# Sixteen extra passes on h ahead of each of 15 gate tiles of the first FFN

## The chip, the core and the metric

The kernel runs on one core of a Trainium2 chip. The metric is the time of one execution on the device in microseconds (us); a stated time is the median of several executions. TensorE multiplies: for each pass it loads up to 128 columns of one operand (a row LDWEIGHTS of the profile, engine PEld) and then streams the columns of the other one through them (a row MATMUL, engine PE), and the result goes to one of eight PSUM banks of 128 partitions and 512 float32 each.

## The reference

Two blocks in sequence, each with two layers, work on one sequence of 512 positions and width 1024. A layer of the first block is a mixer (retention, two convolution branches, gates) and an FFN; a layer of the second block is a mixer alone. The change touches the FFN of the first layer:

```
h = rmsnorm(x, norm_ffn_pre[l])                      # 512 x 1024
up = causal_dwconv(h @ w_up[l], ffn_conv_w[l])       # 512 x 5632, three taps
gate, val = jnp.split(up, 2, axis=-1)                # 512 x 2816 each
f = (jax.nn.silu(gate) * val) @ w_down[l]            # 512 x 1024
x = x + rmsnorm(f, norm_ffn_post[l])
```

## The kernel before

All data are float32. A product is made of three passes: each operand is split into a high part (rounded to the type that the kernel calls F32R, `fp32r` in the rows) and a low part (the rest), and `three` sums high by high, low by high and high by low into one bank. Activations stand transposed: `h` holds 16 tiles of 128 partitions by 512 positions, R(0) to R(7) the high parts of the eight slices of width, R(8) to R(15) the low parts. All sixteen lie side by side in one view of 16 x 512 columns.

Weights come in chunks of 128 x 1024 float32 by DMA from the queue of SyncE into one of four `raw` slots. ScalarE rounds a chunk to its high part `wh` (L957), VectorE subtracts to get the low part `wl` (L1417); these two rings have four slots each.

`ffn(L)` walks over j = 0 to 21 and makes two tiles for each j: `upg{j}` (gate) and `upv{j}` (value). A tile is one weight chunk, one PSUM bank and 24 passes (8 slices of width, three passes each): a pass loads 128 columns of the weights and streams the 512 columns of a slice of h. The first four tiles (j = 0 and 1) are made earlier, in halves of 256 columns, while h is still being finished (`early_first`, `early_second`). Every `mm` is one line (L500), so all these passes have that line in the profile. `tile` first waits for the chunk's two parts, then takes the next bank in turn and waits until its last reader has let it go, then issues the 24 passes; the last of them signals the readers. The queue of TensorE is the written order, and nothing reorders tiles.

Behind a tile, ScalarE (L1183) and VectorE (L1748) take the three taps of the convolution out of the bank, ScalarE makes the sigmoid (L1189), GpSimd (L2132) and VectorE (L1756) the products, and ScalarE and VectorE (L1032, L1427) split the result into high and low parts for the second product of the FFN, which starts when all 44 tiles are made.

Other passes of this kernel that the prediction looks at: products of the type float32 without a split (`f,f` in the rows, in the retention and attention parts), and two small kinds: one that loads 128 columns and streams a single one (`ct,f` with 128x1, in `columns`), and one that streams 128 columns through one column of numbers loaded 128 times (`ct,sm`, in `rows`). Products of the type float32 take two records each.

Of the kernel before, what the change touches and what calls it, by code (L numbers as in the profile page):

```python
# [7 lines left out]
F32R = mybir.dt.float32r  # L8
# [4 lines left out]
P = 128  # L13
S = 512
# [153 lines left out]
NAME = {name: c for c, (name, _) in enumerate(CHUNKS)}  # L168
# [46 lines left out]
def at(*event):  # L215

    return Signal.value.get(event, (None, 0))
# [107 lines left out]

LAYER = {1: 0, 2: 0, 3: 1, 4: 1, 5: 2, 6: 3}
FFN = (2, 4)
ROWS_T = {B: (24, (28, 29), (30, 31), 60) for B in (0, 1, 3)}  # L330
# [30 lines left out]
def build(nc, x_in, wst, vec, cst, tab, gmb, gains_in, out):  # L361
    ctx = ExitStack()
    with ctx:
# [19 lines left out]
        half = sm[:, 144:160]  # L383
        views = {}

        def view(kind, dt, col, n):
            name = f"{kind}{col}_{n}"
            if name not in views:
                views[name] = nc.alloc_sbuf_tensor_at(name, [P, n], dt, offset=base + 4 * col)[:, :]
            return views[name]  # L390
# [4 lines left out]
        def R(i):  # L395

            return view("h", F32R, 0, 16 * S)[:, i * S:(i + 1) * S] if i < 16 else view("r", F32R, i * S, S)
# [82 lines left out]
        banks = Banks()  # L480
# [6 lines left out]
        def tensor(e, w):  # L487
            def take(key, hold=False):
                b, before = banks.take(key, hold)
                if before is not None:  # L490
                    w.wait_ge(*at("free", before))
                return ps[:, b, :]
# [6 lines left out]
            def mm(o, a, b, start, stop):  # L499
                return e.matmul(o, a, b, start=start, stop=stop, skip_group_check=True)  # L500

            def three(o, ah, al, bh, bl, start, stop):
                mm(o, ah, bh, start, False)
                mm(o, ah, bl, False, False)
                return mm(o, al, bh, False, stop)

            def weights(name):
                c = NAME[name]
                w.wait_ge(*at("hi", c))
                w.wait_ge(*at("lo", c))  # L510
                return split_at(c)

            def group(o, h, l, cols, xs, start=True, stop=True):
                for i, (c, (xh, xl)) in enumerate(zip(cols, xs)):
                    last = three(o, h[:, c:c + P], l[:, c:c + P], xh, xl, start and i == 0, stop and i == len(cols) - 1)
                return last

            def tile(name, xs, hold=False):
                slot(name)
                h, l = weights(name)  # L520
                o = take(name, hold)
                group(o, h, l, [k * P for k in range(len(xs))], xs).then_inc(
                    *group_done.up(("done", name), ("closed", NAME[name])))

            def slot(name):
                for step in BESIDE.get(NAME[name], ()):
                    small_step(*step)
# [80 lines left out]
            def rows_by(B, t, n, ks, xs, h, l, cols, last_k, closes=None):  # L608

                ts = slice(t * P, (t + 1) * P)  # L610
                for k, c in zip(ks, cols):
                    last = three(bank(("y", B, t, n)), xs[k][0][:, ts], xs[k][1][:, ts], h[:, c:c + S], l[:, c:c + S],
                                 k == 0, k == last_k)
                ends = (("done", ("y", B, t, n)),) if ks[-1] == last_k else ()
                ends += (("closed", NAME[closes]),) if closes else ()
                if ends:
                    last.then_inc(*group_done.up(*ends))

            def wo(B, xs, ts, c, n):
                name = f"{LAYER[B]}/wo{c}{n}"  # L620
                h, l = weights(name)
                for t in ts:
                    for k in (2 * c, 2 * c + 1):
                        w.wait_ge(*at("m_lo", LAYER[B], k))
                    rows_by(B, t, n, (2 * c, 2 * c + 1), xs, h, l, (0, S), 7, name if t == 3 else None)

            def dn(B, xs, ts, k):
                name = f"{LAYER[B]}/dn{ts[0] // 2}_{k}"
                h, l = weights(name)
                w.wait_ge(*at("f_lo", LAYER[B], k))  # L630
                for t in ts:
                    for n in range(2):
                        rows_by(B, t, n, (k,), xs, h, l, (n * S,), NF - 1, name if n and t == ts[-1] and ts != (2,) else None)
# [45 lines left out]
            def gate_proj(L, b, g, p, ys, ready, first=0, kind="one"):  # L679

                xs = pair(0, 8, 8)
                if first == 0:
                    tile(f"{L}/gate{g}_0", xs)
# [31 lines left out]
            def mixer1(L):  # L715
                xs = pair(0, 8, 8)
                for j in range(4):
                    for nm in ("ca", "cb"):
                        if f"{L}/{nm}{j}" not in EARLY[2 * L]:
                            tile(f"{L}/{nm}{j}", xs)  # L720
# [222 lines left out]
        def scalar(e, w):  # L943
# [97 lines left out]
            def boundary(B):  # L1041
                L = LAYER[B]
                e0 = NAME[EARLY[B][0]] if B < 6 else len(CHUNKS)
                if B in FFN:
                    for k in range(NF):
                        slot(f"{L}/dn0_{k}")
                    for k in range(NF):
                        cut(min(NAME[f"{L}/dn1_{k}"] + LA, e0 - 1))
                        if k == ROWS_AT["y"]:
                            squares(B, 0, "y")  # L1050
                            squares(B, 1, "y")
                        for t in range(2):
                            if k == ROWS_AT[f"new{t}"] + 1:
                                squares(B, t, "x")
                            if k == ROWS_AT[f"lo{t}"]:
                                h_hi(B, t)
                    squares(B, 2, "y")
                    cut(e0 + 2)
                    squares(B, 3, "y")
                    squares(B, 2, "x")  # L1060
                    cut(e0 + 3)
                    squares(B, 3, "x")
                    h_hi(B, 2)
                    h_hi(B, 3)
                    cut(e0 + 5)
                    return
                for c, n in WO:
                    cut(min(NAME[f"{L}/wo{c}{n}"] + LA, e0))
                squares(B, 0, "y")
                squares(B, 1, "y")  # L1070
                if B < 6:
                    squares(B, 0, "x")
                    squares(B, 1, "x")
                squares(B, 2, "y")
                if B == 6:
                    squares(B, 3, "y")
                    return
                h_hi(B, 0)
                cut(e0 + 1)
                squares(B, 2, "x")  # L1080
                h_hi(B, 1)
                cut(e0 + 3)
                squares(B, 3, "y")
                h_hi(B, 2)
                squares(B, 3, "x")
                h_hi(B, 3)
                cut(e0 + 5)
# [319 lines left out]
        def vector(e, w):  # L1407
# [155 lines left out]
            def boundary(B):  # L1563
                L = LAYER[B]
                e0 = NAME[EARLY[B][0]] if B < 6 else len(CHUNKS)
# [608 lines left out]
        def sync(e, w):  # L2174
# [41 lines left out]
            w.wait_ge(s_out, 32 * NT)  # L2216

        programs = ((tensor, nc.tensor), (scalar, nc.scalar), (vector, nc.vector), (gpsimd, nc.gpsimd), (sync, nc.sync))
        for program, _ in programs:
            program(Dry(), DryWaits())  # L2220
# [117 lines left out]
```

## Time and profile before

| | before |
|---|---|
| time, median of 2 runs | 3191.09 us (3190.63 to 3191.54) |
| time of the profiled execution | 3190.44 us |
| its span, first to last instruction | 3189.1 us |
| outside the span | 1.3 us |
| TensorE busy (PE) | 3169.5 us, 99% of the span |
| VectorE, ScalarE, GpSimd busy | 1835.7, 1243.9, 396.0 us |
| mean granted TensorE clock | 0.999 of full speed |

PE counts matmul passes, PEld the loads of columns, which overlap the passes before them. A pass in the profile lasts from its first column to the end of its results, so a row's duration is longer than the distance from one pass to the next; the distance is read from start times.

### The profile page before, as it was taken

The numbers are of one execution on the slowest core, as the hardware profiler recorded it, in microseconds if no ns is written. First come the engines' busy times: TensorE is split into PE (matmuls) and PEld (weight loads), VectorE is DVE, ScalarE is ACT, GpSimd is POOL, SyncE is SP. The second block draws the span as 40 slices with busy tenths as digits, with TensorE's granted clock in tenths as the row PEclk, the third lists the DMA queues.
The fourth block names the chain that finished last, engine by engine and source line by source line (L and its number), as shares of the span: only waits on it lengthen the run. The fifth ranks groups of instructions, "written<-read, shape, count | busy, mean of one in ns | idle before, by whom it ended". The sixth has DMA issues, their size and how long they took to land.

```text
span 3189.1 us, 37007 instructions
## 1 busy us (share of the span) xinstructions
PE 3169.5 (99%) x14964; PEld 2654.6 (83%) x14964; DVE 1835.7 (58%) x2469; ACT 1243.9 (39%) x1866; POOL 396.0 (12%) x293
## 2 busy tenths in 40 slices
PE   8999999999999999999999999999999999999999
PEld 7888888888888888888888888888888888888887
DVE  6875456665687545656557543447545754345744
ACT  3332334344333233434445422236534442224642
POOL 0201212210020121211011000110012000011001
PEclk9999999999999999999999999999999999999999
DMA  4322223235442222323532222222232132222222
GB/s 167 116 99 93 99 93 112 94 132 188 139 125 93 99 93 100 106 97 119 194 125 78 97 99 87 97 86 98 97 122 87 67 104 94 86 99 95 92 94 101
DMA packets 100232, 339.71 MB, mean 107 GB/s; under 512 B 12288, under 2 KB 12544, under 8 KB 99296
## 3 DMA queue, kind: packets, MB, share of 16 engines
q1 hardware_dynamic: 96736, 322.76, 29.8%
q0 software_dynamic: 3184, 14.06, 1.3%
q8 instruction: 120, 1.97, 0.3%
q10 hardware_dynamic: 144, 0.52, 0.1%
q14 instruction: 48, 0.39, 0.0%
HBM read 326.29 MB, written 2.10 MB: 103 GB/s over the span
## 4 chain that ended last, share of the span: by engine, by line
PE 97%; DVE 1%; issue 1%; ACT 0%; DMA 0%; POOL 0%; POOLq 0%
PE ps L500 96%; PE ps L605 1%; PE ps L844 0%; DVE r L1427 0%; DVE wl L1417 0%; DMA X<-x_in 0%; POOL sm L2020 0%; ACT f L1265 0%; DVE h L1560 0%; DVE sm L1853 0%; PE ps L555 0%; DVE f L1553 0%; DVE f L1803 0%; DVE f L1863 0%; DVE r L1835 0%
## 5 line engine op out<-in xcount | busy, mean ns | idle before, releaser
L500 PE MATMUL ps<-h,wh 128*128 128x512 f32 (+1 forms) x5824 | 1702.5, 376 | 2.2 <-DVE h L1560 1.8
L500 PEld LDWEIGHTS ps<-h,wh 128*128 128x128 f32 x5824 | 1066.8, 189 | 199.3 <-issue 4.6
L500 PE MATMUL ps<-h,wl 128*128 128x512 f32 (+1 forms) x2912 | 1093.2, 375 | 0.0
L1417 DVE TENSOR_TENSOR wl<-raw,wh 128x1024 fp32r<-128x1024 f32 (+3 forms) x596 | 751.8, 1272 | 319.6 <-ACT wh L957 318.7
L957 ACT CAST wh<-raw 128x1024 fp32r<-128x1024 f32 (+3 forms) x596 | 595.9, 1008 | 720.1 <-PE ps L500 718.3
L500 PEld LDWEIGHTS ps<-h,wl 128*128 128x128 f32 x2912 | 548.7, 188 | 98.8
L500 PE MATMUL ps<-r,wh 128*128 128x512 f32 x1632 | 503.8, 390 | 0.0
L500 PEld LDWEIGHTS ps<-r,wh 128*128 128x128 f32 x1632 | 305.2, 188 | 62.7
L500 PE MATMUL ps<-r,wl 128*128 128x512 f32 x816 | 317.5, 389 | 0.0
L1032 ACT CAST r<-f 128x512 fp32r<-128x512 f32 x186 | 114.6, 620 | 511.9 <-DVE f L1756 148.5
L500 PE MATMUL ps<-wh,r 128*128 128x512 f32 x960 | 302.6, 390 | 0.3
L1646 DVE TENSOR_TENSOR f<-f,ps 128x512 f32<-128x512 f32 x96 | 65.9, 687 | 385.1 <-PE ps L500 384.9
L1427 DVE TENSOR_TENSOR r<-f,r 128x512 fp32r<-128x512 f32 (+1 forms) x212 | 150.6, 715 | 117.1 <-ACT r L1032 115.8
L500 PEld LDWEIGHTS ps<-wh,r 128*128 128x128 f32 x960 | 180.2, 188 | 39.2 <-ACT r L957 1.9
L2107 POOL TENSOR_TENSOR f<-f,f 128x512 f32<-128x512 f32 x64 | 114.6, 1790 | 771.2 <-DVE f L1646 771.2
L500 PE MATMUL ps<-wl,r 128*128 128x512 f32 x480 | 186.8, 389 | 0.0
L500 PE MATMUL ps<-r,r 128*128 128x512 f32 (+3 forms) x864 | 180.6, 361 | 0.0
L500 PEld LDWEIGHTS ps<-r,wl 128*128 128x128 f32 x816 | 153.2, 188 | 32.0
L1748 DVE SCALAR_TENSOR_TENSOR f<-ps,vt,f 128x511 f32<-128x511 f32 (+1 forms) x176 | 131.4, 747 | 80.6 <-ACT f L1183 77.5
L1440 DVE SCALAR_TENSOR_TENSOR f<-f,vt,f 128x511 f32<-128x511 f32 (+26 forms) x240 | 175.3, 781 | 0.6
L500 PEld LDWEIGHTS ps<-r,r 128*128 128x128 f32 x864 | 146.7, 188 | 21.6
L2132 POOL TENSOR_TENSOR f<-f,f 128x512 f32<-128x512 f32 x44 | 92.4, 2101 | 388.0 <-DVE f L1748 388.0
(152 smaller groups left out, 2085.9 us busy)
## 6 DMA issues: line engine op xcount, KB each, us to landing
raw<-wst SPq DMA_DIRECT2D x544, 512.0 KB, 3.3
raw<-wst SPq DMA_DIRECT2D x48, 320.0 KB, 2.8
f<-gains POOLq DMA_DIRECT2D x6, 1024.0 KB, 5.2
raw<-wst SPq DMA_DIRECT2D x16, 384.0 KB, 3.0
f<-f SPq DMA_DIRECT2D x72, 64.0 KB, 2.0
f<-tab POOLq DMA_DIRECT2D x16, 256.0 KB, 5.0
r<-r SPq DMA_DIRECT2D x32, 128.0 KB, 2.3
X<-x_in SPq DMA_DIRECT2D x4, 512.0 KB, 8.4
```

The costliest lines, as they stand in the source:

```text
L500: return e.matmul(o, a, b, start=start, stop=stop, skip_group_check=True)
L605: last = e.transpose(o[:, i * P:(i + 1) * P], F(H[a])[:, i * P:(i + 1) * P], ident)
L957: e.copy(h[:, 0:WIDTH[c]], raw[:, c % NRAW, 0:WIDTH[c]]).then_inc(*hi_cut.up(("hi", c)))
L1032: e.copy(r, f).then_inc(*act_hi.up(event))
L1417: e.tensor_tensor(l[:, 0:WIDTH[c]], raw[:, c % NRAW, 0:WIDTH[c]], h[:, 0:WIDTH[c]].bitcast(F32), ALU.subtract).then_inc(*lo_cut.up(("lo", c)))
L1427: e.tensor_tensor(lo, f, hi.bitcast(F32), ALU.subtract).then_inc(*dve_lo.up(event))
L1440: e.scalar_tensor_tensor(out=C, in0=F(16 + j)[:, 0:S - s], scalar=vec1(L, "cfw", 31 * j + i)[:, 0:1], in1=C, op0=ALU.mult, op1=ALU.add).th ...
L1646: e.tensor_tensor(F(M + j) if begins else q, q, bank(key), ALU.mult).then_inc(*dve_tile.up(("free", key), *events))
L1748: e.scalar_tensor_tensor(out=q[:, s:S], in0=bank(key)[:, 0:S - s], scalar=vec1(L, "fcw", 3 * (22 * m + j) + 2 - s)[:, 0:1], in1=q[:, s:S], ...
L2107: e.tensor_tensor(F(M + j), F(M + j), gate_at(L, b, j), ALU.add).then_inc(*pool_sum.up(*events))
L2132: e.tensor_tensor(F(t + 1), F(t), F(t + 1), ALU.mult).then_inc(*pool_tile.up(("f_prod", L, j)))
```

## The change

A table `PROBES` names 15 gate tiles, `0/upg4` to `0/upg18`, all of the first layer's FFN, and gives each a kind. In `tile`, after the bank is taken and before the tile's own 24 passes, `probe` issues 16 passes into the same bank. Each of them starts and ends an accumulation of its own, and the tile's first pass overwrites the bank, so nothing of them is used. They load columns of R(1) (or of all of h) and stream columns of R(0) (or of all of h):

| tile | kind | columns loaded | columns streamed |
|---|---|---|---|
| upg4, 5, 6 | load 128, 64, 32 | 128, 64, 32 adjacent | 512 adjacent |
| upg7 | load one | one column, 128 times | 512 adjacent |
| upg8 | stream one | 128 adjacent | one column, 512 times |
| upg9 | load 32, runs of 16 | 32 adjacent | 512 in runs of 16, in turn from 2 halves; the bank is written in the same order |
| upg10 | load 32, runs of 32 | 32 adjacent | 512 in runs of 32, in turn from 4 quarters; the bank likewise |
| upg11, 12 | load 32, banks 32, 64 | 32 adjacent | 256: the first 16 of every 32, or of every 64 |
| upg13 | banks 64 | 128 adjacent | 256: the first 16 of every 64 |
| upg14 | stream every second | 128 adjacent | 512: every second one |
| upg15, 16 | load every 4, 64 | 128: every fourth, every 64th | 512 adjacent |
| upg17 | load 32, half | 32 adjacent | 256 adjacent |
| upg18 | load 32, stream one | 32 adjacent | one column, 512 times |

```
+PROBES = {NAME[f"0/upg{4 + _n}"]: _p for _n, _p in enumerate((
+    ("load", 128), ("load", 64), ("load", 32), ("load one", 128), ("stream one", 512), ("load 32, runs", 16, 2),
+    ("load 32, runs", 32, 4), ("load 32, banks", 32), ("load 32, banks", 64), ("banks", 64), ("stream every second",),
+    ("load every", 4), ("load every", 64), ("load 32, half",), ("load 32, stream one",)))}
...
                 o = take(name, hold)
+                if NAME[name] in PROBES:
+                    probe(o, *PROBES[NAME[name]])
                 group(o, h, l, [k * P for k in range(len(xs))], xs).then_inc(
                     *group_done.up(("done", name), ("closed", NAME[name])))
+
+            def probe(o, kind, *n):
+
+                m = 32 if "load 32" in kind else n[0] if kind == "load" else P
+                a, b, hs = R(1)[:, 0:m], R(0), view("h", F32R, 0, 16 * S)
+                if kind == "load one":
+                    a = R(1)[:, 0:1].to_broadcast([P, P])
+                if "stream one" in kind:
+                    b = R(0)[:, 0:1].to_broadcast([P, S])
+                if "runs" in kind:
+                    o, b = (x.rearrange("p (u c e) -> p c u e", u=n[1], e=n[0]) for x in (o, b))
+                if "banks" in kind:
+                    o, b = o[:, 0:256], hs[:, 0:256 * n[0] // 16].rearrange("p (c e) -> p c e", e=n[0])[:, :, 0:16]
+                    o = o.rearrange("p (c e) -> p c e", e=16)
+                if "half" in kind:
+                    o, b = o[:, 0:256], R(0)[:, 0:256]
+                if kind == "stream every second":
+                    b = hs[:, 0:2 * S].rearrange("p (c two) -> p c two", two=2)[:, :, 0]
+                if kind == "load every":
+                    a = hs[:, 0:n[0] * P].rearrange("p (c n) -> p c n", n=n[0])[:, :, 0]
+                for _ in range(16):
+                    mm(o[0:m], a, b, True, True)
```

## Rows read from the trace of the kernel before

**Rows 1.** The page: span, busy time, granted clock by slice, the last chain.

```profile
span 3189.1 us, 37007 instructions
PE 3169.5 (99%) x14964; PEld 2654.6 (83%) x14964; DVE 1835.7 (58%) x2469; ACT 1243.9 (39%) x1866; POOL 396.0 (12%) x293
PEclk9999999999999999999999999999999999999999
PE 97%; DVE 1%; issue 1%; ACT 0%; DMA 0%; POOL 0%; POOLq 0%
```

**Rows 2.** Windows: the tiles upg2 to upv21; then a stretch of 256-column passes.

```profile
core 0: us, PE busy (x) PEld busy (x) DVE busy (x) ACT busy (x) POOL busy (x), PEclk, DMA share, GB/s
481.00:698.50 217.50, 217.50 (x961) 180.09 (x960) 137.10 (x169) 88.49 (x124) 44.07 (x21) 1.00 0.29 101
466.60:480.90 14.30, 14.30 (x121) 14.30 (x120) 4.05 (x5) 4.02 (x6) 0.00 (x0) 1.00 0.05 15
```

**Rows 3.** Groups by line and shape, 481.0 to 698.5 us.

```profile
line engine op names shapes xcount | busy us, mean ns | idle before us <-releasers
L500 PE MATMUL ps<-h,wh 128*128 128x512 f32 x640 | 197.1, 389 | 0.0
L500 PE MATMUL ps<-h,wl 128*128 128x512 f32 x320 | 124.5, 389 | 0.0
L500 PEld LDWEIGHTS ps<-h,wh 128*128 128x128 f32 x639 | 119.9, 188 | 25.0
...
L1183 ACT ACTIVATE f<-ps,vt 128x512 f32<-128x512 f32 x41 | 28.2, 687 | 53.8 <-PE ps L500 53.8
```

**Rows 4.** Timeline of PE: 512-column passes of the FFN (start, us, what).

```profile
599.93 0.62 PE L500 MATMUL ps<-h,wh 128*128 128x512 f32 x2
600.38 0.39 PE L500 MATMUL ps<-h,wl 128*128 128x512 f32 x1
600.61 0.39 PE L500 MATMUL ps<-h,wh 128*128 128x512 f32 x1
```

**Rows 5.** Timeline of PE: 256-column passes of the early halves.

```profile
470.10 0.40 PE L500 MATMUL ps<-h,wh 128*128 128x256 f32 x2
470.34 0.28 PE L500 MATMUL ps<-h,wl 128*128 128x256 f32 x1
470.46 0.40 PE L500 MATMUL ps<-h,wh 128*128 128x256 f32 x2
```

**Rows 6.** Timeline of PE: eight passes streaming one column; eight loading one column 128 times.

```profile
291.65 0.95 PE L500 MATMUL ps<-ct,f 128*128 128x1 f32 x8
292.45 0.72 PE L500 MATMUL ps<-h,wh 128*128 128x512 f32 x2
...
300.76 1.05 PE L500 MATMUL ps<-ct,sm 128*128 128x128 f32 x8
301.57 0.71 PE L500 MATMUL ps<-h,wh 128*128 128x512 f32 x2
```

**Rows 7.** Timeline of PE: unsplit float32, two records each of 512, 384, 256, 128 columns.

```profile
1747.14 2.32 PE L500 MATMUL ps<-f,f 128*128 128x512 f32 x8
1749.22 0.48 PE L500 MATMUL ps<-r,wh 128*128 128x512 f32 x1
```

## The prediction

> **What bounds the kernel now.** I read the page first: TensorE is busy in 3169.5 of 3189.1 us, the granted clock is at its top in every slice, and the chain that ended last is TensorE's for 97% [rows 1]. An average can hide a stage with another limit, so the second view is a window over the stage of the change, the tiles upg2 to upv21. There PE is busy in 217.50 of 217.50 us at clock 1.00, while VectorE, ScalarE and GpSimd are busy for 137, 88 and 44 us and the DMA engines for 0.29 of the time [rows 2]. The third view, groups by line in that stretch, says who waits for whom: the passes have 0.0 us of idle time before them, and ScalarE's first tap idles 53.8 us until a pass ends [rows 3]. So weights, banks and free slots are always there before TensorE wants them, and whatever is put into its queue here moves the end of the kernel by its own length.
>
> **The price of one pass.** A row's duration (389 ns) is not it, since passes overlap; the distance between starts is. Three passes that stream 512 columns take 599.93 to 600.61, 0.2267 us each [rows 4]; the long window says the same, 217.50 us for 960 passes [rows 2, 3]. Three passes that stream 256 take 470.10 to 470.46, 0.120 us each [rows 5]. At 2.4 GHz, the level of this stretch, 512 and 256 columns alone would be 213.3 and 106.7 ns. Both leave the same 13.3 ns over: a cost of the pass, not of the column. The load of 128 columns is hidden in both: with only one column streamed, eight passes take 291.65 to 292.45, 0.10 us each, and this is then the time of the load [rows 6].
>
> **What the change adds.** Fifteen tiles times 16 passes are 240 passes, 480 records with their loads. Nothing is removed or moved, no DMA and no wait is added. Eleven kinds stream 512 columns and four (the three with banks, and the half) stream 256. At the prices above:
> - 11 x 16 = 176 passes x 0.2267 = 39.9 us
> - 4 x 16 = 64 passes x 0.120 = 7.7 us
> - together 47.6 us.
>
> That sum gives every kind the price of adjacent columns with 128 loaded, which only two rows show. The kinds differ from them as follows, and each difference is bounded from both sides.
>
> Ten kinds load or stream fewer different columns (load 64, seven with load 32, load one, stream one). Below: the 13.3 ns could be the load's and vanish with it, 10 x 16 x 13.3 ns = 2.1 us less. Above: nothing less, since a load is hidden anyway. A column loaded 128 times costs no more than other loads: eight such passes take 300.76 to 301.57, 0.10 us each [rows 6]. I take zero, the value of the nearest row.
>
> Two kinds load every fourth or every 64th column. Below: zero, as the load has 0.2267 us of cover and needs 0.10, so even at half speed it stays about hidden. Above: a load four times as long, 0.40 us, would set the pace and add (0.40 - 0.227) x 16 = 2.8 us a kind, 5.5 for both. No row has such a load. I take a value near the lower end: the 13.3 ns grow with the stretch of memory that the load covers, fourfold, so 40 ns more a pass, 0.64 us a kind, 1.3 us for both.
>
> One kind streams every second column. Below zero extra, above double the time of the pass, 16 x 0.2267 = 3.6 us. Two kinds stream and write in runs of 16 or 32 columns: zero to double again, 3.6 each, 7.2 us. Three kinds stream 16 columns of every 32 or 64: zero to double, 1.9 each, 5.8 us. For these six I take zero, because the nearest row is that of adjacent columns, and the runs are long (the shortest is 16 elements).
>
> Sum: 47.6 + 1.3 = **48.9 us**. With all lower ends it is 45.5; with all upper ends 47.6 + 5.5 + 3.6 + 7.2 + 5.8 = 69.7.
>
> All passes in the rows read adjacent columns. Against strides a rule speaks. The Trainium skill (Advanced Engine Details and Errata, Memory Cachelines) says that SBUF is read in lines of 16 bytes of which an access should use at least two elements, and that PSUM accesses out of sequence slow matmuls. No row of this trace shows either. By that rule both kinds that load every fourth or 64th column, with one float32 a line, would be slow, while every second column and all the runs would not; the sum would then be 47.6 + 5.5 = 53.1 us with the upper end above.
>
> **Who stands behind the added passes.** In each of these tiles the 24 real passes come 3.6 us later (1.9 with 256 columns), after the bank was taken. ScalarE's first tap waits that much longer, with it VectorE, GpSimd and the split of the result; the two weight slots close later, so the casts, the subtractions and SyncE's DMAs behind them wait too. All of this serves tiles that TensorE reaches later by the same amount, so none of it becomes late. The six tiles without a probe at the end, upg19 to upv21 (6 x 24 x 0.2267 = 32.6 us, and upv18 before them), let the readers settle before the second product starts. The cover costs nothing to keep. The clock stays, since TensorE only gets more to do.
>
> **The sum against the profile.** The profiled execution took 3190.44 us, of which 1.3 lie outside the span and stay. 3190.44 + 48.9 = 3239.3; the median of the runs is 0.65 above the profiled one, so I forecast **3240.0 us**, 1.5% above before. Differences under 2% (64 us here) count as no change in this measurement.
>
> **Rivals.**
>
> A, broken patterns cost double. If a stream or a write with gaps runs at half the rate, the groups above add 3.6 (every second), 7.2 (runs) and 5.8 us (banks). Any one group gives 53 to 56 us, about 3244 to 3247; all three 48.9 + 16.6 = 65.5 us, 3256.6. It decides in those six tiles alone: their 16 passes would take 7.3 or 3.8 us instead of 3.6 or 1.9. For it: no pass of this kernel streams with gaps, so no row denies it. Against it: the runs keep 16 or 32 neighbours together. The strided loads at their upper end (53.1 us, 3244.2) belong to this case, as a load that takes one memory access for each column. That is the mechanism of the Trainium skill's rule above.
>
> B, fewer loaded columns make a pass slow; this is the one that ends slower by over 2%. The kernel has passes of a slower type: unsplit float32, eight records with 2 x (512 + 384 + 256 + 128) columns of which each product's pair counts once, 1280 columns in 1747.14 to 1749.22, so 1.625 ns a column against 0.443 [rows 4, 7]. If a load of under 128 columns put the rounded type onto that path, 512 columns would take 0.832 us and 256 would take 0.416. Eight kinds have such loads, five with 512 and three with 256 columns: 80 x 0.605 + 48 x 0.296 = 62.6 us more, 111.5 in all, 3302.6 us (+3.5%). It decides at the first tile with 64 loaded columns, upg5. For it: all passes of the trace load 128 columns. Against it: nothing in the trace ties the speed of a type to the columns loaded.
>
> C, narrow passes run side by side. Passes that use 32 or 64 of the 128 output columns might share the array. Seven kinds at a quarter, (4 x 3.63 + 3 x 1.92) x 3/4 = 15.2 us less, and load 64 at half, 1.8 less: 31.9 us, 3223. Against it: all sixteen write the same partitions of one bank, and every pass in the rows starts only after the one before has streamed [rows 4].
>
> D, the change doesn't do what it says: the passes cost nothing, because they find idle time. The stretch has none [rows 2, 3]. 3191 us.
>
> **How the numbers follow.** Forecast 0.70 (45.5 to about 52 us added), A 0.20, B 0.05, C 0.04, D 0.01. A quarter of A's chance lies above 64 us, so slower by over 2% has 0.05 + 0.05 = 0.10; within 2% 0.70 + 0.15 + 0.04 + 0.01 = 0.90; no case makes it faster by 2%, 0.00. The range begins at the lower ends, 3190.44 + 0.65 + 45.5 = 3236.6, taken as 3236, and reaches into A to 63 us, 3254; that holds 0.70 and most of A's 0.20, and leaves out B, C, D and A's tail.
>
> **What the profile after would show.** 480 records more (37487 instructions), PE still without idle time in the stage, which grows from 217.5 to about 266 us, and every other stage as long as before. In each probed tile the distance between starts of the first 16 passes gives its price: 0.227 us for upg4 to upg10, upg14 and upg18, 0.120 for upg11, 12, 13 and 17, about 0.267 for upg15 and upg16. Below 0.227 in upg5 and upg6 would give the 13.3 ns to the load; 0.45 in upg9, 10 or 14 would be A; 0.83 from upg5 on would be B; a quarter would be C. The forecast fails if one kind alone costs many times its pass, say a load of far columns that takes 1 us (12 us more a kind), or if a change of kind empties the array for microseconds at each of the 30 borders.

## The result and the profile after

The changed kernel takes 3244.1 us (3243.72 to 3244.49) against 3191.09: 53.0 us more, a ratio of 1.0166 (95% interval 1.0122 to 1.021). The interval reaches past 2%, so these two executions alone leave open whether that counts as a change; the repeat below, with four executions, lies under 2%. The forecast was 3240.0 in a range of 3236 to 3254.

The page of the changed kernel, with the same four lines as [rows 1]:

```profile
span 3242.4 us, 37487 instructions
PE 3222.2 (99%) x15204; PEld 2690.8 (83%) x15204; DVE 1838.0 (57%) x2469; ACT 1246.3 (38%) x1866; POOL 396.1 (12%) x293
PEclk9999999999999999999999999999999999999999
PE 97%; DVE 2%; issue 1%; ACT 0%; DMA 0%; POOL 0%; SPq 0%; POOLq 0%
```

There are 480 records more, the clock is at its top as before, and the span grew by 53.3 us, of which TensorE was busy 52.7. The window over the same stage, upg2 to upv21, answers to [rows 2]:

```profile
core 0: us, PE busy (x) PEld busy (x) DVE busy (x) ACT busy (x) POOL busy (x), PEclk, DMA share, GB/s
481.40:750.70 269.30, 269.30 (x1200) 215.80 (x1199) 138.72 (x169) 90.06 (x124) 44.07 (x21) 1.00 0.25 82
```

The stage grew from 217.5 to 269.3 us, by 51.8, and PE is still busy in all of it. The groups by line in that stretch, beside [rows 3]:

```profile
line engine op names shapes xcount | busy us, mean ns | idle before us <-releasers
L1214 ACT ACTIVATE f<-ps,vt 128x512 f32<-128x512 f32 x41 | 28.2, 689 | 104.9 <-PE ps L507 104.9
L507 PE MATMUL ps<-h 128*128 128x512 f32 x96 | 26.5, 431 | 0.0
L507 PEld LDWEIGHTS ps<-h 128*128 128x128 f32 x112 | 22.1, 224 | 5.5 <-issue 3.4
L507 PE MATMUL ps<-h 128*32 128x512 f32 x64 | 15.4, 394 | 0.0
...
L507 PE MATMUL ps<-h 128*32 128x256 f32 x48 | 6.2, 283 | 0.0
L507 PE MATMUL ps<-h 128*64 128x512 f32 x16 | 3.8, 392 | 0.0
...
L507 PE MATMUL ps<-h 128*128 128x256 f32 x16 | 2.1, 286 | 0.0
```

The added passes are the rows `ps<-h`: 240 in all (96 + 64 + 48 + 16 + 16). ScalarE's first tap now idles 104.9 us for TensorE instead of 53.8: the readers got 51 us of cover that they do not need. One mean stands out, 431 ns for the 96 passes of the first shape, where [rows 3] has 389 for the same shape. Six kinds are mixed in it, so the mean only says that one of them is slow. The timeline of PE parts them; the 16 passes of a tile are one row, and the start of the tile's own passes follows:

```profile
503.22 3.79 PE L507 MATMUL ps<-h 128*128 128x512 f32 x16
506.85 0.39 PE L507 MATMUL ps<-h,wh 128*128 128x512 f32 x1
...
561.53 3.66 PE L507 MATMUL ps<-h 128*128 128x512 f32 x16
565.02 0.40 PE L507 MATMUL ps<-h,wh 128*128 128x512 f32 x1
...
643.89 7.41 PE L507 MATMUL ps<-h 128*128 128x512 f32 x16
651.12 0.41 PE L507 MATMUL ps<-h,wh 128*128 128x512 f32 x1
...
662.04 3.92 PE L507 MATMUL ps<-h 128*128 128x512 f32 x16
665.80 0.40 PE L507 MATMUL ps<-h,wh 128*128 128x512 f32 x1
```

From start to start, in this order: 128 adjacent columns loaded 3.63 us, one column streamed 3.49, **every second column streamed 7.23**, every fourth column loaded 3.76. From the starts of all 15 tiles in the trace, in us:

| kind | 16 passes | forecast |
|---|---|---|
| load 128 / 64 / 32 / one column | 3.63 / 3.68 / 3.71 / 3.70 | 3.63 each |
| stream one, with 128 / 32 loaded | 3.50 / 3.50 | 3.63 each |
| runs of 16 / of 32 | 3.84 / 3.75 | 3.63 each |
| banks 32, banks 64 with 32 loaded, banks 64 with 128 | 1.92 / 1.95 / 1.95 | 1.92 each |
| half | 1.89 | 1.92 |
| stream every second | 7.23 | 3.63 |
| load every fourth / every 64th | 3.76 / 3.73 | 4.27 each |
| sum | 51.7 | 48.9 |

The remaining 1.6 us of the span are not in the added passes. By the starts of the same pass in both traces, the changed run is 0.5 us late before the stage begins, loses 0.4 more in small steps within it, and 0.5 in one step at 2482 us of the old time, far behind, where a row of the page has a new wait, `<-DVE r L1866 0.3`. The first is scatter of single executions: in the trace of the same kernel run again (`same_again`, below) that run is 0.4 us early at this point. The 0.4 us within the stage are not scatter. A tile's own 24 passes take 5.44 us behind 16 passes with 128 adjacent columns loaded and 512 adjacent streamed, but 5.45 to 5.50 behind every other kind; `same_again` shows the same 15 numbers to within 2 ns, and with the plain kind in all tiles (e5, below) all 15 are 5.44. So a kind other than the plain one also leaves up to 0.06 us in the passes behind it; why was not seen. The step at 2482 us comes again with 0.2 to 0.4 us in `same_again` and e3 to e5, and its cause stays open.

### The profile page after: what moved, and what is told of

Its sections match the earlier page's. It is cut to its first block, busy times and chain, and to the rows that moved or that the text cites. A ratio compares the mean times of both kernels' runs of the same rounds, so it can differ in the third digit from the quotient of the medians.

```text
span 3242.4 us, 37487 instructions
## 1 busy us (share of the span) xinstructions
PE 3222.2 (99%) x15204; PEld 2690.8 (83%) x15204; DVE 1838.0 (57%) x2469; ACT 1246.3 (38%) x1866; POOL 396.1 (12%) x293
## 4 chain that ended last, share of the span: by engine, by line
PE 97%; DVE 2%; issue 1%; ACT 0%; DMA 0%; POOL 0%; SPq 0%; POOLq 0%
PE ps L507 95%; PE ps L636 1%; PE ps L875 0%; DVE wl L1448 0%; DVE r L1458 0%; DMA X<-x_in 0%; POOL sm L2051 0%; SPq L2217 0%; ACT f L1296 0%; DVE h L1591 0%; DVE sm L1884 0%; DVE r L1866 0%; DVE f L1689 0%; PE ps L586 0%; DVE f L1584 0%
```

## Experiments

Every pass added here writes a bank that the tile's own passes overwrite, as in the change.

**The change again, one kind undone, and all kinds alike.** Four kernels on one chip, timed together with the kernel before (3190.52 us there, 7 runs). `same_again` is the changed kernel. The edits of the others:

```
 e3_adjacent14, upg14 only
-    ("load 32, runs", 32, 4), ("load 32, banks", 32), ("load 32, banks", 64), ("banks", 64), ("stream every second",),
+    ("load 32, runs", 32, 4), ("load 32, banks", 32), ("load 32, banks", 64), ("banks", 64), ("load", 128),
...
 e4_all_second, in place of the table
+PROBES = {NAME[f"0/upg{4 + _n}"]: ("stream every second",) for _n in range(15)}
...
 e5_all_plain, in place of the table
+PROBES = {NAME[f"0/upg{4 + _n}"]: ("load", 128) for _n in range(15)}
```

> The changed kernel once more, beside the next three. All theories: 53 us above the kernel before, as it was.

> One kind is undone: the 16 passes ahead of upg14 stream 512 adjacent columns instead of every second one. If the stream with gaps is what the forecast was short by, this kernel is 3.6 us faster than the changed one and 49 us above the kernel before, which is the forecast. If its cost were covered by work elsewhere, the time would not move.

> All 15 tiles get the kind that streams every second column. If each pass keeps its 452 ns and all of it lies on the path, 15 x 7.23 = 108.5 us above the kernel before, near 3299, over 3% slower. If the price came from the change of kind, with the first passes of a tile, it is the same in each tile and the sum too, but the first tile alone is dearer in the trace.

> All 15 tiles get the plain kind: 128 adjacent columns loaded, 512 adjacent streamed. 15 x 3.627 = 54.4 us above the kernel before, near 3245. So 240 plain passes cost more than the 240 mixed ones, because four kinds of the change stream only 256 columns. If the other kinds cost something that no tile's own passes show, this kernel comes out under 54.4.

| kernel | us, median of 4 | above before | ratio, 95% interval |
|---|---|---|---|
| same_again | 3243.14 | 52.6 | 1.0164, 1.0148 to 1.0181 |
| e3_adjacent14 | 3239.44 | 48.9 | 1.0154, 1.0138 to 1.0169 |
| e4_all_second | 3300.41 | 109.9 | 1.0344, 1.0328 to 1.0359 |
| e5_all_plain | 3246.13 | 55.6 | 1.0173, 1.0158 to 1.0189 |

Undoing the one kind gives back 3.7 us, against 7.23 - 3.63 = 3.60 from the rows. Fifteen tiles of it cost 109.9, against 15 x 7.23 = 108.5, and fifteen plain ones 55.6 against 15 x 3.627 = 54.4. So a pass in this stage moves the end by its own length, whatever its kind, to within 0.8 to 1.4 us over all 240, and the kind that streams every second column is what the forecast was short by. Its price does not come from the change of kind at the border of a tile: in the changed kernel the first two of the 16 passes start 437 ns apart and the others 450 to 453, so each pass is dear, and in e4 all 15 tiles show the same. Groups by line of e4 from 481.2 to 807.0 us have all 240 passes at a mean of 630 ns without idle time.

```profile
L504 PE MATMUL ps<-h 128*128 128x512 f32 x240 | 111.1, 630 | 0.0
```

**Why every second column is dear.** One kernel, a kind for each of 20 tiles, 16 passes each. The brackets give what is loaded, what is streamed and, if it is not the first columns of the bank, what is written: the first column in h (or in the bank), the number of columns, and how many of every how many are taken (2, 1: one of two). The words behind `#` are added here.

```
+    ('0/upg5', (512, 128, 128, 128), (0, 512, 2, 1)),      # every second
...
+    ('0/upg10', (512, 128, 128, 128), (0, 512, 4, 2)),     # two of four
...
+    ('0/upg13', (512, 128, 128, 128), (0, 512, 8, 4)),     # four of eight
+    ('0/upg14', (512, 128, 128, 128), (2, 512, 8, 4)),     # the same from column 2 on
...
+    ('0/upg20', (512, 128, 128, 128), (0, 256, 256, 256), (0, 256, 4, 2)),   # write two of four
```

> Twenty tiles of the first FFN get 16 added passes each, with 128 adjacent columns loaded (one tile: 32), and other ways to stream. Theory 'pairs': TensorE takes two neighbouring columns by one access, and an access costs the time of two columns. Then every second, third, fourth, eighth and 16th column all cost the same double distance, about 452 ns a pass; two of four cost 227, but two of four from column 1 on, which lie in two accesses each, cost 452; four of eight, also from column 2 on, and eight of 16 cost 227; adjacent columns from column 1 or 2 on cost 227. Theory 'lines of four': an access brings four neighbours at the time of four columns. Every second column costs 452, every third about 650, every fourth and more 900, two of four 452, four of eight 227, four of eight from column 2 on 452. Theory 'slow mode': any step other than one halves the rate, 452 for every second to 16th, 227 for every pair, odd or even. 256 columns: half of these, 120 adjacent and 227 for every second one. Writing pairs or fours with gaps: 120 if a write with gaps is free, 227 if it halves the rate.

Timeline of PE, in this order: every second, every fourth, two of four, four of eight, four of eight from column 2 on.

```profile
517.32 7.41 PE L525 MATMUL ps<-h 128*128 128x512 f32 x16
524.54 0.41 PE L525 MATMUL ps<-h,wh 128*128 128x512 f32 x1
...
553.54 7.52 PE L525 MATMUL ps<-h 128*128 128x512 f32 x16
560.88 0.41 PE L525 MATMUL ps<-h,wh 128*128 128x512 f32 x1
...
607.45 7.41 PE L525 MATMUL ps<-h 128*128 128x512 f32 x16
614.68 0.41 PE L525 MATMUL ps<-h,wh 128*128 128x512 f32 x1
...
662.05 3.86 PE L525 MATMUL ps<-h 128*128 128x512 f32 x16
665.75 0.40 PE L525 MATMUL ps<-h,wh 128*128 128x512 f32 x1
...
676.68 7.41 PE L525 MATMUL ps<-h 128*128 128x512 f32 x16
683.91 0.41 PE L525 MATMUL ps<-h,wh 128*128 128x512 f32 x1
```

From start to start: 7.22, 7.34, 7.23, **3.70** and **7.23** us. By the same reading every third column costs 7.18, every eighth 6.88, every 16th 6.92, two of four from column 1 on 7.23, two of eight 7.35, eight of 16 3.73, adjacent columns from column 1 on 3.78 and from column 2 on 3.74. With 256 columns it is the same, 3.67 for every second and 3.71 for every fourth against 1.91 for adjacent ones; that every second column reads only R(0), so the price is not one of streaming from the part of h whose columns are being loaded. All three theories fall in the form in which they were written. "Lines of four" fails because every fourth column costs no more than every second one (it should have been 14). "Pairs" fails because two neighbours of four are no cheaper than single ones. "Slow mode" fails because four of eight are fast from column 0 on and slow from column 2 on, with the same steps. What fits all of these rows, within 6%: columns go at full rate where all four of an aligned group (columns 4n to 4n + 3, 16 bytes) are streamed one after the other, and any other column takes about twice as long, however far the next one is. That is a rule that fits the rows; how the chip reads the columns was not seen. Writing 256 adjacent columns to two of every four of the bank, or to four of every eight, costs nothing: 1.91 us, the same as 256 columns written side by side in the same kernel.

**Loads, and what the 13.3 ns are.** Two more kernels of this kind, 26 and 20 tiles. The three kernels were timed once each, beside the kernel before: e1 is 100.9 us above it (its added passes make 100.0), e2 78.4 (73.7) and e6 73.0 (71.1). What is read from them are distances within one trace.

```
 e2_loads
...
+    ('0/upv4', (512, 96, 96, 96), (0, 512, 512, 512)),       # load 96, stream 512
...
+    ('0/upg13', (512, 128, 3, 1), (0, 128, 128, 128)),       # load every third, stream 128
...
 e6_length
...
+    ('0/upv4', (512, 32, 32, 32), (0, 128, 128, 128)),       # load 32, stream 128
...
+    ('0/upv11', (512, 128, 128, 128), (0, 384, 8, 6)),       # stream six of eight, 384 in all
...
+    ('0/upv13', (512, 128, 128, 128), (0, 256, 2, 1), 'f32'),   # unsplit float32, every second
...
```

> Twenty-six tiles of the first FFN get 16 added passes each, with other columns loaded, and 512, 256 or 128 adjacent columns streamed. With 512 streamed: if the 13.3 ns that a pass takes beyond its columns grow with the columns loaded, 96 columns take 223 ns and 32 take 217; if they come from the place of the load, 32 columns from another place (32 or 96 columns further, or from the low parts of h) differ from the 232 ns that 32 columns took before; if they come from the stream alone, all lie at 227 to 235. With 128 streamed the load sets the pace: 111 ns for 128 adjacent columns. Theory 'pairs' holds for loads too: every second, third, fourth, eighth and 64th column all at 220 ns, as a load of every fourth column already showed 308 ns instead of 188. Theory 'lines of four' for loads: every second about 150, every third between, fourth and more 220. Rival, a load pays by distance: the 64th costs more than the fourth. One column loaded 128 times 111 or less; 64 and 32 columns 60 to 70, with the stream as the bound. With 256 streamed: 120 adjacent, every fourth 220.

With 128 columns streamed the load sets the pace. Timeline of PE in e2_loads: 128 adjacent, every second, every third, every fourth column loaded.

```profile
643.23 1.90 PE L531 MATMUL ps<-h 128*128 128x128 f32 x16
644.96 0.45 PE L531 MATMUL ps<-h,wh 128*128 128x512 f32 x1
...
650.52 1.99 PE L531 MATMUL ps<-h 128*128 128x128 f32 x16
652.35 0.44 PE L531 MATMUL ps<-h,wh 128*128 128x512 f32 x1
...
657.87 2.83 PE L531 MATMUL ps<-h 128*128 128x128 f32 x16
660.54 0.44 PE L531 MATMUL ps<-h,wh 128*128 128x512 f32 x1
...
666.07 3.79 PE L531 MATMUL ps<-h 128*128 128x128 f32 x16
669.65 0.73 PE L531 MATMUL ps<-h,wh 128*128 128x512 f32 x1
```

The first pass of each sixteen starts under the long pass before it, so the distances are taken from the second start to the last: 112, 118, 174 and 235 ns a load; every eighth column takes 240, every 64th 220. A load therefore behaves otherwise than a stream: every second column is nearly free, every third costs half more, and from every fourth on a load takes about double, whatever the distance. Both theories of the expectation missed the 118 ns, and the rival by distance is out, as the 64th column costs less than the fourth. Two columns of a group of four seem to be enough here: among every third column half of the columns have another in their group and half have none, and the mean of 118 and 235 is 176. With 512 columns streamed most of the load stays hidden (233 to 245 ns a pass with gaps, 227 without). With 256 streamed it does not: 120 adjacent, 120 every second, 174 every third, 233 every fourth.

The same kernel answers the question of the 13.3 ns. With 512 streamed, 96, 64 and 32 loaded columns take 230, 230 and 230 to 232 ns: fewer columns loaded do not shorten a pass, so the 13.3 ns do not come from the columns loaded, and the place that the 32 come from changes it by under 2 ns.

> Twenty tiles of the first FFN get 16 added passes each. Eight load 32 columns and stream 64 to 512 adjacent ones in steps of 64. If the time beyond 1/2.4 ns a column is a fixed 13.3 ns a pass, as the prediction read it: 40, 67, 93, 120, 147, 173, 200, 227 ns. If it is a cost of the column, about 0.445 ns each and 3 ns a pass: 32, 60, 88, 117, 145, 174, 202, 231 ns. Three load 128 and stream 320, 384, 448: 147, 173, 200 fixed; 145 to 150, 170 to 177, 199 to 202 by column. Three stream one column 128, 256 and 512 times with 32 loaded: 219 for 512 as before; 59, 112, 219 if a repeated column costs 0.417 ns and a fixed 5.5 ns. Two stream six of eight and twelve of 16 columns, 384 in all: if only columns of a full group of four go at full rate, six of eight has two thirds of its columns in full groups and costs about 225 ns, and twelve of 16 costs 174; if any gap halves the rate only for groups that are cut, the same; if every pattern of less than whole runs is slow, both 340. Every second of 768: 340. Three stream 256 columns of the unsplit float32, adjacent, every second, every fourth: 430 ns each (two records of 215) if a column with gaps is limited to one in two clocks, which this type takes anyway; 860 if gaps double any type.

Timeline of PE in e6_length: 32 columns loaded with 128 and 512 streamed; six of eight; then unsplit float32, 256 adjacent, every second, every fourth (two records a pass).

```profile
508.50 1.12 PE L525 MATMUL ps<-h 128*32 128x128 f32 x16
509.46 0.46 PE L525 MATMUL ps<-h,wh 128*128 128x512 f32 x1
...
553.97 3.87 PE L525 MATMUL ps<-h 128*32 128x512 f32 x16
557.68 0.40 PE L525 MATMUL ps<-h,wh 128*128 128x512 f32 x1
...
616.02 3.80 PE L525 MATMUL ps<-h 128*128 128x384 f32 x16
619.66 0.39 PE L525 MATMUL ps<-h,wh 128*128 128x512 f32 x1
...
644.33 7.07 PE L525 MATMUL ps<-h 128*128 128x256 f32 x32
651.05 0.58 PE L525 MATMUL ps<-h,wh 128*128 128x512 f32 x1
...
656.69 7.41 PE L525 MATMUL ps<-h 128*128 128x256 f32 x32
663.75 0.59 PE L525 MATMUL ps<-h,wh 128*128 128x512 f32 x1
...
669.41 14.60 PE L525 MATMUL ps<-h 128*128 128x256 f32 x32
683.42 0.82 PE L525 MATMUL ps<-h,wh 128*128 128x512 f32 x1
```

With 32 loaded, a pass takes 32 ns for 64 columns, 60 for 128, 89 for 192, 118 for 256, 144 for 320, 174 for 384, 202 for 448 and 232 for 512. A fixed 13.3 ns would give 40 and 67 for the first two and 227 for the last. Some 0.445 ns a column and 3 ns a pass fit all eight within 2 ns. So with 32 columns loaded most of the extra time belongs to the column. With 128 loaded the same kernel leaves it open: 320, 384 and 448 columns take 146, 175 and 202 ns, where the fixed cost would give 147, 173 and 200 and the cost by column 145, 174 and 202; 256 and 512 columns (120 and 226.7) are nearer to the fixed cost. Shorter streams do not show it, as there the load sets the pace. One column streamed again and again, with 32 loaded, takes 59, 112 and 219 ns for 128, 256 and 512, nearer to 1/2.4 ns a column, so the extra time seems to go with columns that have to be read anew. Six of eight cost some 227 ns for 384 columns: two thirds in full groups at 0.443 ns and one third in cut ones at twice that make 227. Twelve of 16, three full groups in every four, cost 175 and every second column 341, both near their expectation. In the unsplit type every second column is nearly free (7.06 us against 6.72 for adjacent ones) and every fourth one doubles (14.0). The expectation had the first right and missed the second. A record of this type starts 215 ns behind the one before it for 256 adjacent columns, about two periods of 2.4 GHz a column (213), and with gaps it behaves like the loads.

## Why the prediction came out as it did

**What bounds the kernel, and who stands behind the added passes**: right, and shown by e3 to e5 in both directions. The stage grew by the length of its passes and 0.4 us behind them, TensorE waited for nothing in it, and the clock stayed.

**Plain passes at 47.6 us**: right for the kinds that it was read from. Adjacent columns cost 3.627 us for 16 passes, as [rows 4] said, and the six kinds with fewer different columns and no gaps (load 64, 32 and one, stream one twice, half) lie within 0.13 us of their price.

**Streams with gaps at zero**: this is the step that failed, for one kind of six. Every second column cost 3.60 us more, its upper end of 3.6. The nearest row was one of adjacent columns, and it said nothing about groups of four. The runs (0.21 and 0.12 us more) and the banks (0 to 0.03) were rightly taken as free, and the reason given, that neighbours stay together, holds in a sharper form: what counts is whole aligned groups of four.

**Strided loads at 0.64 us each**: too high; 0.13 and 0.10. The load does take longer (the row of LDWEIGHTS above has a mean of 224 ns for 112 loads, beside 188 in [rows 3]), but it doubles rather than quadruples, and the 235 ns of every fourth column are about the length of one pass. The reason behind the 0.64, that the 13.3 ns grow with the stretch that the load covers, was wrong: such passes took 6 to 8 ns more, not 40, and e2 shows no part of the 13.3 ns that goes with the columns loaded. The 0.10 us a load came from passes of another type [rows 6]; for this type e2 has 0.112.

**The 13.3 ns as a cost of the pass, not of the column**: wrong by e6 where 32 columns are loaded; for the 128 of the rows that it was read from, e6 does not decide. It did no harm to the sum because both prices were taken at their own lengths.

The errors add to +3.6 for the stream, -1.05 for the loads and +0.3 for all others, 2.9 us. With the 1.6 us outside the added passes the span grew by 4.4 us more than forecast; by the medians it is 4.1. The 53.0 us lie past the 45.5 to about 52 of the case that was held the likeliest; the range covers them because it reaches into rival A. That the loads gave back 1.05 us by an error of the other sign was luck. That e3 lands on the forecast's 48.9 is partly chance, as its tiles make 48.1 of it.

**The rivals**: A, which had a chance of 0.20, was right in one of its three groups, at the 3.6 us that it named. B is out: 32 loaded columns take 3.71 us and not 13. C is out: the same 3.71 us are not a quarter of 3.63. D is out: the end moved by 53.0 us.

The Trainium skill's rule (Advanced Engine Details and Errata, Memory Cachelines) was weighed for the strided loads and put every second streamed column on the free side, since two of its float32 share a line of 16 bytes. The size of the group agrees with these traces, and so does the need of two elements a line for a load (118 ns for every second column, 235 for every fourth). For the stream of this type it does not: two elements a line cost the double, 452 ns, and one costs no more than two. So the 53.1 us that the prediction worked out by this rule come near the measured 53.0 by chance: the two loads that it charged with 5.5 us cost 0.23, and the stream that it left free cost 3.6. The other half of the rule, that PSUM accesses out of sequence slow matmuls, is not borne out for two of four columns written, 120 ns a pass with and without gaps; single columns with gaps were not run.

## What to carry to other kernels

Stream the moving operand of a rounded-float32 product in whole aligned groups of four columns: runs of four, eight, 16 or 32 with the gaps that ran here cost at most 6% more, while every second column, or runs of four that straddle two groups, double the pass. The loaded operand is far more patient: under a stream of 512 columns the steps that ran here (second, fourth, eighth, 64th) cost some 8% at most, but under 256 columns every third one already sets the pace. Where an engine has no idle time in a stage, price added work by start-to-start distances of the same shape, and treat a shape that no row shows as unknown rather than as free.

## What the runs showed that was not expected

- Loading fewer columns makes a pass no shorter but slightly longer: 226.7 ns with 128, 230 with 96 or 64, 230 to 232 with 32.
- A stream that repeats one column is the fastest of all, 218.8 ns for 512, with 128 or 32 columns loaded.
- Adjacent streams from column 1 or 2 on take 236 and 234 ns, and loads from column 1 or 16 on 232 and 233: the 226.7 ns of the passes of this stage in the kernel before are the best of the streams of 512 different columns that ran here.
- Why every eighth and 16th column (431 and 433 ns) is a little cheaper than every second (453) and every fourth (460) stays open.
- TensorE's clock can fall while the profile shows it busy without a gap. In e2_loads, after the 16 passes that load every fourth column and stream only 128 (235 ns each) and again after those with every eighth (240 ns), the tile's own passes ran apart by 0.42 us instead of 0.227: the lower level, 1.2 GHz, for most of the stretch that follows. After every 64th column (220 ns each) the clock stayed. Windows of that kernel (PEclk is the third number from the right): the passes with every fourth column and the stretch behind them; then two passes of the latter:

```profile
core 0: us, PE busy (x) PEld busy (x) DVE busy (x) ACT busy (x) POOL busy (x), PEclk, DMA share, GB/s
666.10:669.60 3.50, 3.50 (x17) 3.50 (x17) 2.58 (x3) 1.62 (x2) 0.00 (x0) 0.92 0.00 0
669.60:673.00 3.40, 3.40 (x11) 2.73 (x11) 0.06 (x1) 0.00 (x0) 0.00 (x0) 0.58 0.46 154
```

```profile
670.61 0.63 PE L531 MATMUL ps<-h,wl 128*128 128x512 f32 x1
671.03 0.63 PE L531 MATMUL ps<-h,wh 128*128 128x512 f32 x1
```

The two falls cost some 2.5 us: the 24 own passes of these tiles take 6.84 and 6.74 us, against 5.54 behind every 64th column. They are part of why that kernel is 78.4 us above the kernel before (3268.8 against 3190.4) where its added passes make 73.7. In the stage of the changed kernel the clock stayed at its upper level (1.00). What exactly makes it fall was not tried.
